# Windowed attention of a two-layer diffusion backbone: the products with the values of two steps issued together at every odd step

## What was changed

At the even steps TensorE no longer multiplies with the values; at the odd steps it does so for the step before and for its own, one right behind the other. No other engine's program is changed.

```diff
                             if u == 1 and n:
                                 spread(n - 1)
                             side(NU * n + u, 0)
-                            pv(n, u)
+                            if u % 2:
+                                pv(n, u - 1)
+                                pv(n, u)
                             side(NU * n + u, 1)
```

## What the kernel has to compute

```python
def window_attention(q, k, v, k_ctx, v_ctx, sink, scale):
    ...
    def block(args):
        i, qi = args
        start = i * QBLK
        ki = lax.dynamic_slice_in_dim(k_pad, start, span, axis=1)
        vi = lax.dynamic_slice_in_dim(v_pad, start, span, axis=1)
        ...
        s_ctx = jnp.einsum('bqkgd,bckd->bkgqc', qi, k_ctx).astype(jnp.float32) * scale
        s_win = jnp.einsum('bqkgd,bskd->bkgqs', qi, ki).astype(jnp.float32) * scale
        s_win = jnp.where(valid, s_win, NEG_INF)
        p = jax.nn.softmax(jnp.concatenate([s_ctx, s_win, sink_col], axis=-1), axis=-1).astype(v.dtype)
        return (jnp.einsum('bkgqc,bckd->bqkgd', p[..., :n_ctx], v_ctx)
                + jnp.einsum('bkgqs,bskd->bqkgd', p[..., n_ctx:n_ctx + span], vi))
```

## Baseline

| | before |
|---|---|
| median of three runs | 3049.51 us (3048.3 to 3057.88) |
| profiled execution, its own time | 3050.67 us |
| its span | 3048.9 us |
| mean granted clock of TensorE | 0.982 |
| TensorE busy | 2911.8 us (96%) |
| VectorE busy | 1811.4 us (59%) |
| ScalarE busy | 1349.0 us (44%) |
| GpSimd busy | 702.6 us (23%) |

### Its profile

The page is one execution under the profiler, slowest core; times in us unless marked ns, Lnnn a source line. Parts: engine busy times, 40 slices in busy tenths (PEclk is TensorE's granted clock), DMA queues, the critical chain, the costliest instruction groups (busy, mean ns, idle before and its releaser), DMA issues. The chain is left out here.

```text
span 3048.9 us, 38038 instructions
## 1 busy us (share of the span) xinstructions
PE 2911.8 (96%) x13994; PEld 2106.6 (69%) x13994; DVE 1811.4 (59%) x2476; ACT 1349.0 (44%) x2138; POOL 702.6 (23%) x509
## 2 busy tenths in 40 slices
PE   5998999999999999999999999969999999999999
PEld 2563444444478888889998887834548788888887
DVE  5124655556536888888863444346653878887442
ACT  4014565655624444446652432136662544445231
POOL 0002555555610233330000000034550133331000
PEclk9998999999999999999999999979999999999999
DMA  9920000000030222225664431032211122224453
GB/s 380 375 93 2 5 3 4 4 2 2 7 117 29 83 83 83 83 83 175 189 206 126 143 102 49 35 73 65 59 46 48 64 83 83 83 83 148 137 171 100
DMA packets 101750, 282.86 MB, mean 93 GB/s; under 512 B 12129, under 2 KB 27745, under 8 KB 94562
## 3 DMA queue, kind: packets, MB, share of 16 engines
q1 hardware_dynamic: 101602, 280.88, 28.4%
HBM read 237.97 MB, written 27.26 MB: 87 GB/s over the span
## 5 line engine op out<-in xcount | busy, mean ns | idle before, releaser
L1370 ACT ACTIVATE z_wh<-part 128x512 fp32r<-128x512 f32 x266 | 166.3, 629 | 337.1 <-PE PS L1241 194.3
L1746 DVE TENSOR_TENSOR z_wdl<-part,z_wdh 128x512 fp32r<-128x512 f32 (+3 forms) x208 | 148.8, 721 | 256.5 <-ACT z_wdh L1423 256.3
L1241 PE MATMUL PS<-s_uh,z_wl 128*128 128x512 f32 x736 | 286.6, 389 | 0.0
L1240 PE MATMUL PS<-s_ul,z_wh 128*128 128x512 f32 x736 | 286.5, 389 | 0.0
L1239 PE MATMUL PS<-s_uh,z_wh 128*128 128x512 f32 x736 | 286.4, 389 | 0.0
L1423 ACT ACTIVATE z_wdh<-part 128x512 fp32r<-128x512 f32 (+3 forms) x208 | 135.3, 655 | 303.1 <-DMA part<-in_w_down 302.0
L2403 POOL TENSOR_TENSOR X<-X 128x1024 f32<-128x1024 f32 x96 | 229.3, 2388 | 63.1 <-ACT X L2629 62.2
L1667 DVE TENSOR_TENSOR z_wl<-part,z_wh 128x512 fp32r<-128x512 f32 x266 | 218.4, 833 | 34.4 <-ACT z_wh L1370 34.4
L1226 POOL TENSOR_TENSOR part<-part,part 128x512 f32<-128x512 f32 x38 | 56.5, 1487 | 775.1 <-DMA part<-in_w_up 775.1
L2629 ACT ACTIVATE X<-PS 128x512 f32<-128x512 f32 x252 | 145.0, 593 | 143.0 <-PE PS L2425 135.6
L2725 DVE TENSOR_REDUCE part<-PS 128x1 f32<-128x512 f32 (+1 forms) x312 | 161.8, 579 | 17.1 <-PE PS L2528 16.3
(11 more groups left out here) (410 smaller groups left out, 7565.9 us busy)
## 6 DMA issues: line engine op xcount, KB each, us to landing
part<-in_w_up SPq DMA_DIRECT2D x132, 512.0 KB, 3.6
part<-in_mod_w SPq DMA_DIRECT2D x48, 1024.0 KB, 7.4
part<-in_w_down SPq DMA_DIRECT2D x96, 256.0 KB, 2.7
gated<-part SPq DMA_DIRECT2D x44, 512.0 KB, 2.6
part<-gated SPq DMA_DIRECT2D x87, 256.0 KB, 5.2
part<-in_w_down SPq DMA_DIRECT2D x32, 384.0 KB, 3.1
part<-in_w_down SPq DMA_DIRECT2D x32, 320.0 KB, 3.2
part<-in_w_down SPq DMA_DIRECT2D x48, 192.0 KB, 2.4
```

Of the source, the lines that this page charges most:

```text
L1240: pe.matmul(bank_, w_h, x_l, start=False, stop=False, skip_group_check=further)
L1241: return pe.matmul(bank_, w_l, x_h, start=False, stop=stop, skip_group_check=further)
L1370: act.activation(wh[i][:, :], full[b][i], ACT.Copy).then_inc(s["hi"], 1)
L1746: dve.tensor_tensor(wdl[j][:, :width(e)], wd[j][:, :width(e)], wdh[j][:, :width(e)].bitcast(F32), ALU.subtract).then_inc(s["wdl"], 1)
```

## A guess before measuring

The prediction took TensorE to set the pace. From 3049.5 us it added 15.9 for gaps left idle, took off 3.3 for merged groups and added a guessed 2 for late exponentials: about 3064 us, range 3054 to 3075.

## Timing with the edit

About level: a run takes 0.5% more time than it did.

| | before | after |
|---|---|---|
| median of the runs taken together with the changed kernel (6 each) | 3056.14 us (3048.3 to 3060.76) | 3068.17 us (3064.46 to 3074.68) |
| profiled execution, its own time | 3050.67 us | 3065.35 us |
| its span | 3048.9 us | 3063.6 us |
| mean granted clock of TensorE | 0.982 | 0.981 |
| TensorE busy in the span | 2911.8 us | 2907.2 us |

The ratio after to before is 1.005, with a 95% interval of 1.0033 to 1.0066: slower by half a percent, and clear of the noise. The two medians of the table differ by 12.0 us. TensorE is busy for less time and the kernel still takes longer, so the answer must be in its idle time.

A forecast was written before the change was run, and what follows sets the result against it.

The forecast's parts named there:

- TensorE sets the pace: In a steady stretch of the second attention TensorE is busy 40.93 of 41 us, so its own idle time counts.
- a cost of 0.22 us that does not depend on its columns: Each group of values' products pays about 0.22 us; two together pay once, giving 3.3 us over 15 even steps.
- the wait between the maxima: At 21 even steps the gap between two maxima stays as long and becomes idle, costing 15.9 us.
- The sum: Whole kernel: 3049.5 + 15.9 - 3.3 + 2, about 3064 us.
- The way to the other side: Second maximum hardly waits, so all 36 merged groups pay 0.22 us less: 3041.6 us; chance of faster 0.07.
- The last head: There and at the starts of heads, scores wait for exponentials with nothing in between: 2 us together, a guess.
- A fall of the clock in new gaps: TensorE's granted clock falling in the new gaps would take the time above the range; no size or own chance given.

## Looking back

### Why the prediction was right

A maximum here is the group of products from which VectorE takes one row maximum. The main cause: at 21 even steps the products with the values stood between two maxima and filled the time in which the second maximum had to wait for VectorE's reduction of the first. The change took them out of that time, and the time stayed as idle time of TensorE. Over nine steady heads TensorE's idle time rose from 1.6 to 16.8 us, in 18 gaps of 0.83 and 0.96 us, its busy time fell by 4.6 us, and the stretch grew from 178.0 to 188.7 us. With the pairs kept out of just those steps the same stretch took 176.6 us.

- That TensorE sets the pace was right: over those nine heads it was busy 176.4 of 178.0 us, so every gap put into it was paid in full. VectorE was busy there for 115 us, ScalarE for 113, GpSimd for 98, and all three within 1 us of that after the change.
- That a group of these products has a cost of 0.22 us that does not depend on its columns, and that two groups in a row pay it once, was right: merged groups took 1.30 and 1.51 us where the single ones took 0.65 + 0.87 and 0.87 + 0.87. Over the 27 pairs of nine heads that is 5.9 us; TensorE's busy time fell by 4.6 us. The other 1.3 us is, by an estimate, a matter of counting: the modelled end of a maximum's last matmul overlapped the values' products by 0.07 us (start 2140.68, 0.22 long, next start 2140.83), and stands alone now ahead of 18 gaps, 18 x 0.07 = 1.3 us.
- That the wait between the maxima keeps its length and becomes idle was right at u=4, where it was 1.05 us from the last matmul of the one to the first of the next, before and after, and at u=0 in six of nine heads, with 1.18 us before and after. In the other three, the ones in which TensorE idled 0.41 us before, it fell from 1.64 to 1.18 us: the forecast read that idle time as the rule at u=0, and as one that stays. The sum did not use it. It charged 0.64 us at u=4 and 0.86 us at u=0, less 0.22 us at u=2, so 1.28 us for a head and 11.5 for nine; measured were 10.6 us, 1.18 us for a head, and the three shorter waits, 1.4 us together, are one reason why it is less.
- The way to the other side, that queues and later waits would take the gaps up (3041.6 us), did not come about: the gaps stood in every head and nothing later gave them back. Deciding were the runs with and without pairs at those steps, 188.65 and 176.63 us over the nine heads.
- The last head was put at 2 us, a guess, and that term was too small: it cost 4.1 us, and with the pairs out of the last head alone it was back at 21.86 us (21.88 before). ScalarE is as busy there as TensorE (12.5 and 12.4 us of 15.9 before), as it also prepares the next stage's operands; the scores issued in the second step wait for an exponential that comes after the copy of the previous head's output, and with no values' products to do meanwhile TensorE idles 0.85 and 2.65 us where it idled 0.56 and 1.28. Then the granted clock falls to the lower of its two levels, 1.2 instead of 2.4 GHz, for about 7 us: 0.69 as the mean over 11 us, so by an estimate 11 x 0.31 = 3.4 us. A fall of the clock in new gaps had been named as what might take the time above the range; it came at one place, and not in the steady heads, where the clock stayed at 1.00 with gaps of 0.83 and 0.96 us.
- The sum, 14.6 us, agrees with the measured ratio: 0.5% of 3049.5 us is 15 us, with an interval of 10 to 20. The medians taken together differ by 12.0 us (3056.14 and 3068.17), and the kernel before, run again, was itself 6.6 us above the 3049.5 from which the forecast started. The traces give 12.0 us for the attention (from the first row of maxima to the last sum, 254.4 to 266.3 us), of which 10.6 in the nine steady heads, 4.1 in the last and 2.7 less in the first heads. The latter goes with the granted clock, whose mean in the first heads was 0.87 in the trace after and 0.80 in the one before, and is no effect of the change that these runs can show: two kernels with the same program in those heads differed by 1.8 us. The rest of the 14.7 us between the two spans lies outside the attention's steps: 2.1 us before the first row of maxima and 0.6 behind the last sum, in parts whose program is the same. So the mechanism held, but that 14.6 and 14.7 meet so closely is luck: the nine heads cost 0.9 us less than charged, the last head 2.1 us more than the guess, and the 2.7 us less in the first heads and the 2.7 us more outside the attention, neither of them foreseen, cancel.

The Trainium skill, Perfetto Trace Analysis, section Optimization Strategy, says that one and the same gap repeating on the engine that should be saturated can mean that there is not enough room in SBUF or PSUM for the next tile. This case's trace agrees: the 0.83 and 0.96 us repeat in every head, and the next tile is the pair of PSUM banks that the reduction still reads. A second pair of banks for the maxima was not tried, so that this would cure it is not shown: the other six are taken by the scores, the output, and the norms and rotations.

Moving one maximum of each even step into an odd step, so that the values' products stand between them again, did not repair it. That table of side work alone, without any pairing, made the kernel slower by 0.31% (0.18 to 0.44%). It cost 7.4 us in the nine heads: TensorE idled 4.6 us ahead of maxima, most of it where a reduction had come to stand behind three operations of 0.69 us on VectorE, and 3.2 us ahead of the row of maxima, which had come too close behind the last maximum, against 1.6 us of idle time before. With that table in both, pairing shortened the nine steady heads from 185.4 to 183.3 us: pairing is a small gain wherever no wait loses its filling.

### What to carry to other kernels

Before work is moved together on a saturated engine, look at what waits on either side of the place that it leaves: if two neighbours share a buffer that another engine must clear, the work in between was free of charge there, and it is paid in full where it goes. What tells is the distance from the last instruction of the one neighbour to the first of the next; if it equals the other engine's latency already, nothing can be taken out of it. And moving one piece of side work moves its partner on the other engine too, so look at what stands ahead of it there.

### What the runs showed of the hardware

The clock's fall behind a gap had been thought of as a risk of the steady heads. There, gaps of 0.83 and 0.96 us, two in each head of about 21 us, left it at 1.00 in both traces that have them. In the last head it fell in all three kernels whose trace has the gap of 2.65 us, to means of 0.69, 0.69 and 0.55 over some 11 us, each time with another gap of 0.85 us shortly ahead of it. Of the four without it, all with a gap of 1.27 or 1.28 us, three stayed at 1.00 over the last head and one, with only u=2 paired, was at 0.90:

```profile
2264.00:2281.31 17.31, 13.41 (x68) 5.95 (x69) 2.81 (x3) 12.72 (x21) 10.15 (x10) 0.90 0.00 0
```

So much the same gap came with a fall in one trace and without one in three others.
